# Every second weight piece of a late ring of buffers is loaded from ScalarE's DMA queue

## The chip, the cores and the metric

One Trainium2 chip, eight cores, one launch. All cores run the same program on their own tokens; each reads the whole set of weights, and no core talks to another. The time is that of the slowest core, in microseconds (us) on the device.

## The reference

One layer of a hybrid encoder in float32: eight heads of forgetting attention and eight of gated DeltaNet, fed by one input projection, joined by one output projection, then a SwiGLU feed-forward part, with a LayerNorm after each.

```python
proj = h @ w_in_l
...
out = jnp.concatenate([fo, go.astype(fo.dtype)], axis=-1) @ w_out_l
...
xp = layer_norm(DEEPNORM_ALPHA * xp + mp, ln_mix_g[l], ln_mix_b[l])
...
return (jax.nn.silu(x @ w_gate) * (x @ w_up)) @ w_down
```

256 prompt tokens and 8 x 16 new tokens are worked on; D_MODEL is 2048, D_FF 5632. Each core computes keys and values of the whole prompt, and everything else for its 48 tokens alone (16 new ones, 32 of the prompt).

## The kernel before

The weights are cut into 408 pieces of 128 x 1024 float32 (512 KB), which are used strictly in order: `PIECE_OF[g]` says to which column tile or block piece `g` belongs. Pieces 0 to 111 are the input projection, 112 to 143 the output projection (blocks of eight pieces), 144 to 319 gate and up, and 320 to 407 down.

Each piece goes through four hands. SP (SyncE) loads it into a slot. ScalarE copies it to `w_hi` in float32r (`split_act`, L351), the high part, and VectorE subtracts that from the piece to get `w_lo` (`split_dve`, L358), which counts up the semaphore `w_split`. TensorE then multiplies with both parts (`own_piece`, L411) and counts up `w_used`. There are SPLIT = 4 buffers of high and low parts, so the high part of piece g + 4 waits for `w_used` of g. After a slot's piece is split, the slot is free.

How many slots there are depends on what else needs the memory. Up to piece 91 there are three (the tile `raw`). From `MID_PIECE` = 92 on there are 12, in regions that the mixers no longer need; from `LATE_PIECE` = 112 on there are 19 (`RING_LATE`). The seven new ones, slots 12 to 18 (four in `region_ext`, one in `region_cv`, two in `region_x`), are filled first by pieces 124 to 130. So piece 131 is the first one of the full ring, and from there on piece g takes the slot of piece g - 19. `BEFORE[g]` is the piece that had the slot before. In the trace a slot shows by its tile: `region_vn`, `S`, `kc`, `raw` and so on.

All loads are in one queue, in the order of g, each behind a wait for its slot:

```python
for g in range(PIECES):
    if BEFORE[g] is not None:
        sp.wait_ge(sem("w_split"), BEFORE[g] + 1)
    elif g >= MID_PIECE:
        slot_free(sp, SLOT[g] - RING)
    sp.dma_start(slots[SLOT[g]], d["w"][g]).then_inc(sem(f"w_loaded{SLOT[g]}"), 16)
```

`slot_free` waits for whatever used the region of a new slot. The order on each engine is written out by hand: ScalarE's loop over g evacuates a finished block (`evac_act`, L430), makes the high part of piece g + 4, and then does what is due of mixers, activations or norms. Nothing else stands in SP's queue in the late part but the four stores of the output at the very end.

Of the kernel before, what the change touches and what calls it, by code (L numbers as in the profile page):

```python
# [56 lines left out]
RING, RING_MID, RING_LATE = 3, 12, 19  # L57
SPLIT = 4
# [13 lines left out]
PIECES = len(PIECE_OF)  # L72
# [4 lines left out]
MID_PIECE = LAST_PIECE[B_FQ] + 5  # L77
LATE_PIECE = LAST_PIECE[B_OUT - 1] + 1
SLOT = [g % RING if g < MID_PIECE else (g - MID_PIECE) % RING_MID for g in range(LATE_PIECE)]
LATE_ORDER = [(LATE_PIECE - MID_PIECE + n) % RING_MID for n in range(RING_MID)] + list(range(RING_MID, RING_LATE))  # L80
SLOT += [LATE_ORDER[(g - LATE_PIECE) % RING_LATE] for g in range(LATE_PIECE, PIECES)]
LOADS = [SLOT[:g + 1].count(SLOT[g]) for g in range(PIECES)]
BEFORE = [max((e for e in range(g) if SLOT[e] == SLOT[g]), default=None) for g in range(PIECES)]
TURN_LAG = 2


# [15 lines left out]

G_QC = max(LAST_PIECE[B_GQ + 1] + TURN_LAG + 1, 2 * T_GROW + 2)
G_SILU, G_QK, G_GO, G_ROWS, G_RMS, G_OTURN = (G_QC + n for n in (4, 7, 12, 15, 16, 19))
G_FOX = LAST_PIECE[B_FQ + 1]
G_RMS_FOX = G_FOX + H + 3
G_OTURN_FOX = G_RMS_FOX + 3
G_Z = [LAST_PIECE[B_Z + i] + TURN_LAG for i in range(2)]

# [57 lines left out]
def encoder_layer(nc, d):  # L167
# [3 lines left out]
    def sem(name):  # L171
        if name not in sems:
            sems[name] = top.enter_context(nc.semaphore(name))
        return sems[name]
# [4 lines left out]
    with top:  # L179
# [118 lines left out]
        slots = [raw[:, n, :] for n in range(RING)] + [of_vcb, region_vm[:], region_z[:, H * P:2 * H * P]] + \  # L298
# [45 lines left out]
        def split_act(act, g):  # L344

            if g >= PIECES:
                return
            act.wait_ge(sem(f"w_loaded{SLOT[g]}"), 16 * LOADS[g])
            if g >= SPLIT:
                act.wait_ge(sem("w_used"), g - SPLIT + 1)  # L350
            nc.scalar.activation(w_hi[:, g % SPLIT, :], slots[SLOT[g]], ACT.Copy).then_inc(sem("w_high"), 1)  # L351
# [99 lines left out]
        def weights_sp(sp):  # L451
            for q in range(4):
                sp.dma_start(xn[:, 4 * q:4 * q + 4, :], d["x"][:, 4 * q:4 * q + 4, :]).then_inc(sem(f"x_in{q}"), 16)
            sp.dma_start(vecs[:], d["vecs"]).then_inc(sem("vecs_in"), 16)
            sp.dma_start(wg, d["wg"]).then_inc(sem("wg_in"), 16)
            sp.dma_start(cn[:], d["consts"]).then_inc(sem("consts_in"), 16)
            for g in range(PIECES):
                if BEFORE[g] is not None:
                    sp.wait_ge(sem("w_split"), BEFORE[g] + 1)
                elif g >= MID_PIECE:  # L460
                    slot_free(sp, SLOT[g] - RING)
                sp.dma_start(slots[SLOT[g]], d["w"][g]).then_inc(sem(f"w_loaded{SLOT[g]}"), 16)

        def slot_free(sp, n):


            if n == 0:
                sp.wait_ge(sem("fv_copied"), H)
                for i in range(VT):
                    sp.wait_ge(sem(f"v_stored{i}"), 16 * len(range(i, H, VT)))  # L470
            elif n == 1:
                sp.wait_ge(sem("ss_stored"), 16)
            elif n == 2:
                sp.wait_ge(sem("sp_stored"), 16)
            elif n < 9:
                sp.wait_ge(sem("o_ps"), 1)
            elif n < 14:
                sp.wait_ge(sem("o_ps"), 2)
                sp.wait_ge(sem("fk_stored"), 16)
            else:  # L480
                sp.wait_ge(sem("o_turned"), 2)
# [128 lines left out]
        def entry_act(act):  # L610
            for q in range(4):
                act.wait_ge(sem("ln_centred"), q + 1)
                nc.scalar.activation(sq0[q], xn[:, 4 * q:4 * q + 4, :], ACT.Square).then_inc(sem("ln_sq"), 1)
            act.wait_ge(sem("vecs_in"), 16)
            for q in range(4):
                for k in range(4 * q, 4 * q + 4):
                    act.wait_ge(sem("ln_scaled"), k + 1)
                    nc.scalar.activation(xn[:, k, :], xn[:, k, :], ACT.Identity, bias=vecs[:, 1, k:k + 1])\
                        .then_inc(sem("xn_ready"), 1)

                k = slice(4 * q, 4 * q + 4)
                act.wait_ge(sem("xn_ready"), 4 * q + 4)
                nc.scalar.activation(xs_hi[:, k, :], xn[:, k, 0:KV], ACT.Copy).then_inc(sem("xs_high"), 1)
            act.wait_ge(sem("xst_zero"), 1)
            nc.scalar.activation(xst[:, :, 0:OWN], xn[:, :, PROMPT:], ACT.Copy).then_inc(sem("xst_high"), 1)
# [38 lines left out]
        def gates_act(act):  # L664
            act.wait_ge(sem("small_in"), 16 * 7)
            nc.scalar.activation(ea, alog[:], ACT.Exp)
            act.wait_ge(sem("mag"), 1)
            act_link(act, nc.scalar.activation(mag, mag, ACT.Exp, scale=-1.0))
            nc.scalar.activation(mag, mag, ACT.Ln, bias=1.0).then_inc(sem("lnmag"), 1)
            nc.scalar.activation(beta[:], gate[:, :, 16:24], ACT.Tanh, scale=0.5).then_inc(sem("tanhb"), 1)  # L670
# [773 lines left out]
        AT_ONCE = (B_FFN - 1, BLOCKS - 1)  # L1444
        TURN_AT = {LAST_PIECE[b] + (0 if b in AT_ONCE else TURN_LAG): b for b in range(BLOCKS)}
        SUM_AT = {g + (0 if b in AT_ONCE else TURN_LAG): b for g, b in TURN_AT.items()}
        END_OF = {LAST_PIECE[b]: b for b in range(BLOCKS)}
# [46 lines left out]
        with nc.Block() as block:  # L1494

            @block.sync
            def _(sp):
                weights_sp(sp)
                for i in range(4):
                    sp.wait_ge(sem("y_ready"), i + 1)  # L1500
                    sp.dma_start(quarter(d["o_y"], i), quarter(res2, i)).then_inc(sem("y_stored"), 16)
                sp.wait_ge(sem("y_stored"), 16 * 4)
# [62 lines left out]
            @block.scalar  # L1565
            def _(act):
                entry_act(act)
                for g in range(SPLIT):
                    split_act(act, g)
                gates_act(act)  # L1570
                steps = {T_SUMS: sums_act, T_V0: v0_act, T_V1B: v1b_act, T_STATE: state_act, T_GROW: grow_act}
                own_steps = {G_SILU - 1: q_act, G_RMS: lambda act: rms_act(act, 0), G_OTURN + 1: mix_act,
                             G_RMS_FOX: lambda act: rms_act(act, 1), G_OTURN_FOX + 1: mst_act}
                own_steps |= {g: lambda act, i=i: z_act(act, i) for i, g in enumerate(G_Z)}

                def tick(t):
                    if t in steps:
                        steps[t](act)
                    if T_KTURN <= t <= T_KTURN + H:
                        kturn_act(act, t - T_KTURN)  # L1580
                    if T_VTURN <= t <= T_VTURN + H:
                        vturn_act(act, t - T_VTURN)
                    if T_A <= t <= T_AS:
                        a_act(act, t - T_A)
                    if t == T_SOLVE + 2 * (LEVELS - 2):
                        for g in range(H // 2):
                            t_turn_act(act, g)
                    if T_FV <= t < T_FV + H:
                        fv_act(act, t - T_FV)
                    if t < FKT:  # L1590
                        tanh_act(act, t)

                def attend(h):
                    if 2 <= h < H + 2:
                        pturn_act(act, h - 2)
                    if 0 <= h < H:
                        probs_act(act, h)
                for g in range(PIECES):
                    if g in END_OF:
                        evac_act(act, END_OF[g])  # L1600
                    split_act(act, g + SPLIT)
                    b = TURN_AT.get(g, BLOCKS)
                    if b < B_OUT:
                        queries_act(act, b)
                    elif B_FFN <= b < B_DOWN and (b - B_FFN) % 2 == 0:
                        ffn_act(act, b)
                    if g in TILE_END:
                        evac_tile_act(act, TILE_END[g])
                    if tick_at(g) is not None:
                        tick(tick_at(g))  # L1610
                    attend(g - G_FOX)
                    if g in own_steps:
                        own_steps[g](act)
                    if g == LAST_PIECE[B_FFN - 1]:
                        row_square_act(act, res, 0)
                        x1_high_act(act)
                row_square_act(act, res2, 1)
# [145 lines left out]
```

## Time and profile before

| | us |
|---|---|
| median of 3 runs | 943.79 (941.71 to 982.9) |
| span of the profiled execution, slowest core (2) | 937.7 |
| spans of all eight cores | 929.6 to 937.7 |
| VectorE / ScalarE busy in it | 706.3 / 526.4 |
| TensorE matmuls / weight loads busy in it | 787.2 / 615.6 |
| data moved by the DMA engines of the core | 224.38 MB |

The span is from the first to the last instruction of that core. The profiled execution has no other time on record; the median of the runs is 6.1 us above its span. A DMA share of 1.00 means that all 16 DMA engines of the core had a packet in work all the time. SPq is SP's queue: its rows are the DMA issues, with the time that the issuing engine spent in each.

### The profile page before, as it was taken

The page shows a single profiled execution, that of the slowest core. Times are in us where ns is not written, and L with a number is a line of the kernel's source. Part 1 is how long each engine was busy: PE and PEld are TensorE (multiplying, and loading weights), DVE is VectorE, ACT ScalarE, POOL GpSimd, SP SyncE. Part 2 cuts the span into 40 slices and gives each one's busy share as a digit, 9 for nine tenths or more (in the row PEclk, how much of TensorE's full clock was granted, in tenths as well). Part 3 has the DMA queues.
Part 4 walks back from the last instruction along what each step waited for, and adds up shares of the span by engine and source line. Part 5 has one row for each costly group of instructions (what it writes and reads, how often), then busy time and mean ns, then how long its engine had stood idle before and what let it go on. Part 6 is the DMA issues. An engine that isn't in the chain of part 4 may idle for free.

```text
span 937.7 us, 11530 instructions; the slowest of 8 cores (929.6 to 937.7 us)
## 1 busy us (share of the span) xinstructions
PE 787.2 (84%) x4331; PEld 615.6 (66%) x4331; DVE 706.3 (75%) x940; ACT 526.4 (56%) x723; POOL 29.9 (3%) x48
## 2 busy tenths in 40 slices
PE   2589999999998998889787899787787778787775
PEld 1389999999888997746565666455454545454443
DVE  5957789875995347466699899878787878777776
ACT  1455654542343444344587687767767766666663
POOL 2000010100000004000000000000000000000000
PEclk9679999999999998969899799999999999999999
DMA  8034553363554448793599999999999999999992
GB/s 250 26 97 139 171 176 129 128 190 100 182 183 139 126 130 233 228 313 118 161 317 337 319 330 331 327 328 327 325 327 335 323 336 314 337 323 340 323 338 115
DMA packets 61895, 224.38 MB, mean 239 GB/s; under 512 B 7232, under 2 KB 7904, under 8 KB 61584
## 3 DMA queue, kind: packets, MB, share of 16 engines
q1 hardware_dynamic: 60336, 218.61, 72.3%
q0 software_dynamic: 1504, 5.04, 1.8%
q8 instruction: 34, 0.56, 0.2%
q14 instruction: 21, 0.17, 0.1%
HBM read 219.87 MB, written 3.76 MB: 238 GB/s over the span
## 4 chain that ended last, share of the span: by engine, by line
PE 37%; DMA 37%; DVE 19%; ACT 5%; issue 2%; SPq 0%; ACTq 0%; DVEq 0%
PE bank L380 20%; DVE w_lo L358 11%; DMA raw<-in_w 9%; DMA region_ext<-in_w 6%; PE bank L411 4%; DMA region_vn<-in_w 4%; DMA region_z<-in_w 4%; ACT w_hi L351 4%; DMA region_cv<-in_w 2%; DMA region_x<-in_w 2%; DMA region_vm<-in_w 2%; DMA region_t<-in_w 2%; DMA kc<-in_w 2%; DMA vcb<-in_w 2%; DMA region_x<-in_x 1%
## 5 line engine op out<-in xcount | busy, mean ns | idle before, releaser
L358 DVE TENSOR_TENSOR w_lo<-raw,w_hi 128x1024 fp32r<-128x1024 f32 x146 | 176.6, 1221 | 105.1 <-ACT w_hi L351 104.6
L411 PE MATMUL bank<-w_hi,xst 128*128 128x512 f32 x448 | 199.2, 445 | 49.2 <-DVE w_lo L358 43.4
L351 ACT ACTIVATE w_hi<-raw 128x1024 fp32r<-128x1024 f32 x146 | 152.5, 1054 | 138.5 <-PE bank L380 68.7
L380 PE MATMUL bank<-xs,w_hi 128*128 128x272 f32 x1024 | 200.7, 294 | 0.6 <-ACT region_x L1486 0.6
L411 PE MATMUL bank<-w_lo,xst 128*128 128x512 f32 x448 | 180.9, 404 | 0.0
L411 PEld LDWEIGHTS bank<-w_hi,xst 128*128 128x128 f32 x448 | 87.0, 194 | 118.4 <-DVE w_lo L358 82.5
L380 PEld LDWEIGHTS bank<-xs,w_hi 128*128 128x128 f32 x1024 | 163.5, 191 | 1.5 <-ACT region_x L1486 0.8
L380 PE MATMUL bank<-xs,w_lo 128*128 128x272 f32 x512 | 149.4, 292 | 0.0
L411 PE MATMUL bank<-w_hi,xs 128*128 128x512 f32 x240 | 104.3, 434 | 28.6 <-DVE w_lo L358 24.4
L380 PEld LDWEIGHTS bank<-xs,w_lo 128*128 128x128 f32 x512 | 97.6, 191 | 0.0
L411 PEld LDWEIGHTS bank<-w_lo,xst 128*128 128x128 f32 x448 | 87.6, 195 | 12.1
L411 PE MATMUL bank<-w_lo,xs 128*128 128x512 f32 x240 | 95.4, 397 | 0.0
L411 PEld LDWEIGHTS bank<-w_hi,xs 128*128 128x128 f32 x240 | 45.5, 190 | 68.0 <-DVE w_lo L358 35.5
L358 DVE TENSOR_TENSOR w_lo<-region_ext,w_hi 128x1024 fp32r<-128x1024 f32 x60 | 72.5, 1223 | 12.2 <-ACT w_hi L351 11.2
L351 ACT ACTIVATE w_hi<-region_ext 128x1024 fp32r<-128x1024 f32 x60 | 62.6, 1056 | 22.1 <-DMA region_ext<-in_w 18.8
L411 PEld LDWEIGHTS bank<-w_lo,xs 128*128 128x128 f32 x240 | 45.8, 191 | 6.7
L358 DVE TENSOR_TENSOR w_lo<-region_t,w_hi 128x1024 fp32r<-128x1024 f32 x35 | 42.3, 1221 | 8.5 <-ACT w_hi L351 8.0
L358 DVE TENSOR_TENSOR w_lo<-region_vn,w_hi 128x1024 fp32r<-128x1024 f32 x34 | 41.3, 1223 | 9.6 <-ACT w_hi L351 9.2
L358 DVE TENSOR_TENSOR w_lo<-region_x,w_hi 128x1024 fp32r<-128x1024 f32 x30 | 36.4, 1224 | 10.0 <-ACT w_hi L351 9.8
L351 ACT ACTIVATE w_hi<-region_t 128x1024 fp32r<-128x1024 f32 x35 | 36.8, 1056 | 12.5 <-DMA region_t<-in_w 9.0
L351 ACT ACTIVATE w_hi<-region_vn 128x1024 fp32r<-128x1024 f32 x34 | 35.6, 1055 | 11.2 <-DMA region_vn<-in_w 9.9
L436 PEld LDWEIGHTS bank<-cn,region_a 128*128 128x128 f32 x272 | 35.6, 195 | 7.2 <-ACT region_a L430 4.6
(330 smaller groups left out, 1040.8 us busy)
## 6 DMA issues: line engine op xcount, KB each, us to landing
raw<-in_w SPq DMA_DIRECT2D x146, 512.0 KB, 4.9
region_ext<-in_w SPq DMA_DIRECT2D x60, 512.0 KB, 19.2
region_t<-in_w SPq DMA_DIRECT2D x35, 512.0 KB, 18.7
region_vn<-in_w SPq DMA_DIRECT2D x34, 512.0 KB, 18.8
region_x<-in_w SPq DMA_DIRECT2D x30, 512.0 KB, 19.0
vcb<-in_w SPq DMA_DIRECT2D x18, 512.0 KB, 18.9
region_vm<-in_w SPq DMA_DIRECT2D x18, 512.0 KB, 19.0
region_z<-in_w SPq DMA_DIRECT2D x18, 512.0 KB, 18.4
```

Of the source, the lines that this page charges most:

```text
L351: nc.scalar.activation(w_hi[:, g % SPLIT, :], slots[SLOT[g]], ACT.Copy).then_inc(sem("w_high"), 1)
L358: nc.vector.tensor_tensor(w_lo[:, g % SPLIT, :], slots[SLOT[g]], w_hi[:, g % SPLIT, :], ALU.subtract)\
L380: last = nc.tensor.matmul(bank[tile % 2][:, 0:KV], w[:, g % SPLIT, c], x[:, k, :], start=(k == 0 and j == 0), stop=(k == KD - 1 and j == 2))
L411: last = nc.tensor.matmul(bank[b % 2][:, :], rows[:, k, :], w[:, g % SPLIT, c], start=(k == 0 and w is w_hi), stop=(g == LAST_PIECE[b] and ...
L436: last = nc.tensor.matmul(bank[b % 2][:, i * 96:(i + 1) * 96], ev(b)[:, i * P:(i + 1) * P], const("fold"), start=True, stop=True)
```

## The change

Pieces from `ACT_PIECE` = 131 on with an odd number are issued by ScalarE, on its own DMA queue; all others stay with SP. The loading code is moved into `load_piece`, which is the same for either queue: the wait for the slot, then the DMA. ScalarE calls it through `load_next_act` behind the high part of piece g + SPLIT, with e = g + SPLIT - 2; `NEXT[e]` is the piece that takes the slot of e. So in ScalarE's order the load of piece e + 19 stands behind the high part of e + 2, and waits for `w_split` of e.

```diff
+NEXT = {BEFORE[g]: g for g in range(PIECES) if BEFORE[g] is not None}
+ACT_PIECE = LATE_PIECE + RING_LATE
...
             for g in range(PIECES):
-                if BEFORE[g] is not None:
-                    sp.wait_ge(sem("w_split"), BEFORE[g] + 1)
-                elif g >= MID_PIECE:
-                    slot_free(sp, SLOT[g] - RING)
-                sp.dma_start(slots[SLOT[g]], d["w"][g]).then_inc(sem(f"w_loaded{SLOT[g]}"), 16)
+                if g < ACT_PIECE or g % 2 == 0:
+                    load_piece(sp, g)
+
+        def load_piece(queue, g):
+
+            if BEFORE[g] is not None:
+                queue.wait_ge(sem("w_split"), BEFORE[g] + 1)
+            elif g >= MID_PIECE:
+                slot_free(queue, SLOT[g] - RING)
+            queue.dma_start(slots[SLOT[g]], d["w"][g]).then_inc(sem(f"w_loaded{SLOT[g]}"), 16)
+
+        def load_next_act(act, e):
+
+            g = NEXT.get(e, 0)
+            if g >= ACT_PIECE and g % 2:
+                load_piece(act, g)
...
                     split_act(act, g + SPLIT)
+                    load_next_act(act, g + SPLIT - 2)
```

On ScalarE before, from the high part of piece 113 to that of 118 (slots 9, 10, 11 and 0 to 2; L1324 is the scaling of the attention output, L430 an evacuation, L1488 and L1146 belong to the DeltaNet gate):

```order
L351 ACTIVATE w_hi<-region_vn 128x1024 [waits w_used,w_loaded9]
L351 ACTIVATE w_hi<-S0 128x1024 [waits w_used,w_loaded10]
L1324 ACTIVATE xs<-bank7,nw 128x8x48 [waits xs_zero,o_turned]
L430 ACTIVATE region_a<-bank1 128x512 [waits turned,w_used]
L351 ACTIVATE w_hi<-kc 128x1024 [waits w_used,w_loaded11]
L351 ACTIVATE w_hi<-raw 128x1024 [waits w_used,w_loaded0]
L351 ACTIVATE w_hi<-raw 128x1024 [waits w_used,w_loaded1]
L1488 ACTIVATE dec<-bank1 128x192 [waits turned]
L1146 ACTIVATE region_x<-dec 128x192 [waits acc_free]
L351 ACTIVATE w_hi<-raw 128x1024 [waits w_used,w_loaded2]
```

The same place in the changed kernel, where the first two loads of this queue, pieces 131 and 133, stand (line numbers are 13 higher past the new functions, 2 higher ahead of them):

```order
L353 ACTIVATE w_hi<-region_vn 128x1024 [waits w_used,w_loaded9]
L353 ACTIVATE w_hi<-S0 128x1024 [waits w_used,w_loaded10]
L469 DMA region_vn<-in_w 128x1024 [waits w_split]
L1337 ACTIVATE xs<-bank7,nw 128x8x48 [waits xs_zero,o_turned]
L432 ACTIVATE region_a<-bank1 128x512 [waits turned,w_used]
L353 ACTIVATE w_hi<-kc 128x1024 [waits w_used,w_loaded11]
L353 ACTIVATE w_hi<-raw 128x1024 [waits w_used,w_loaded0]
L469 DMA S0<-in_w 128x1024 [waits w_split]
L353 ACTIVATE w_hi<-raw 128x1024 [waits w_used,w_loaded1]
L1501 ACTIVATE dec<-bank1 128x192 [waits turned]
L1159 ACTIVATE region_x<-dec 128x192 [waits acc_free]
L353 ACTIVATE w_hi<-raw 128x1024 [waits w_used,w_loaded2]
```

The load of piece 131 comes between the high part of piece 114 and the scaling; from here on every second high part has a load behind it, with a wait for a split.

On SP before, from the first fills of the new slots (pieces 124 to 130) on:

```order
L462 DMA region_ext<-in_w 128x1024 [waits fk_stored,o_ps] x4
L462 DMA region_cv<-in_w 128x1024 [waits fk_stored,o_ps]
L462 DMA region_x<-in_w 128x1024 [waits o_turned] x2
L462 DMA region_vn<-in_w 128x1024 [waits w_split] x2
L462 DMA S0<-in_w 128x1024 [waits w_split]
L462 DMA kc<-in_w 128x1024 [waits w_split]
L462 DMA raw<-in_w 128x1024 [waits w_split] x3
L462 DMA vcb<-in_w 128x1024 [waits w_split]
```

In the changed kernel:

```order
L469 DMA region_ext<-in_w 128x1024 [waits fk_stored,o_ps] x4
L469 DMA region_cv<-in_w 128x1024 [waits fk_stored,o_ps]
L469 DMA region_x<-in_w 128x1024 [waits o_turned] x2
L469 DMA region_vn<-in_w 128x1024 [waits w_split]
L469 DMA kc<-in_w 128x1024 [waits w_split]
L469 DMA raw<-in_w 128x1024 [waits w_split]
L469 DMA vcb<-in_w 128x1024 [waits w_split]
L469 DMA region_z<-in_w 128x1024 [waits w_split]
```

The seven first fills stay on SP; behind them only every second piece is left (the second half of `region_vn`, `kc`, one of `raw`, `vcb`), so the pieces in SP's queue are two apart.

## Rows read from the trace of the kernel before

**Rows 1.** The page: busy time of each engine; the span in 40 slices.

```profile
PE 787.2 (84%) x4331; PEld 615.6 (66%) x4331; DVE 706.3 (75%) x940; ACT 526.4 (56%) x723; POOL 29.9 (3%) x48
...
DMA  8034553363554448793599999999999999999992
GB/s 250 26 97 139 171 176 129 128 190 100 182 183 139 126 130 233 228 313 118 161 317 337 319 330 331 327 328 327 325 327 335 323 336 314 337 323 340 323 338 115
```

**Rows 2.** Stretches of core 2: busy us (instructions), clock, DMA share, GB/s.

```profile
480.00:540.00 60.00, 49.34 (x211) 37.20 (x209) 53.97 (x76) 42.80 (x53) 0.00 (x0) 0.89 1.00 329
540.00:560.00 20.00, 18.95 (x83) 13.65 (x84) 19.93 (x21) 17.64 (x21) 0.00 (x0) 1.00 1.00 331
560.00:600.00 40.00, 35.58 (x151) 23.81 (x149) 36.21 (x37) 31.04 (x34) 0.00 (x0) 1.00 1.00 332
600.00:920.00 320.00, 249.02 (x954) 156.41 (x953) 253.88 (x237) 221.98 (x228) 0.00 (x0) 0.99 1.00 329
```

**Rows 3.** Who waited for whom, 600 to 920 us: us, times, longest.

```profile
ACT w_hi L351 <- DMA region_ext<-in_w: 17.1, 33, 1.1
...
ACT w_hi L351 <- DMA S<-in_w: 4.5, 10, 0.9
ACT w_hi L351 <- PE bank L411: 2.3, 3, 1.1
```

**Rows 4.** Instructions in order of time, from 462 us: start, us, what.

```profile
462.95 2.60 SPq L462 DMA_DIRECT2D region_ext<-in_w  x4
463.60 1.21 DVE L358 TENSOR_TENSOR w_lo<-region_vn,w_hi 128x1024 fp32r<-128x1024 f32 x1
...
466.91 1.06 ACT L351 ACTIVATE w_hi<-S 128x1024 fp32r<-128x1024 f32 x1 [6.02 <-PE bank L411]
...
467.20 1.33 SPq L462 DMA_DIRECT2D region_vn<-in_w  x2
...
488.73 1.99 ACT L351 ACTIVATE w_hi<-region_x 128x1024 fp32r<-128x1024 f32 x2
```

**Rows 5.** SP's issues of weights, 60 to 380 us: duration in ns, min/median/max.

```profile
L462 SPq DMA_DIRECT2D raw<-in_w x85: 327/328/737, 68.6 to 375.4; - x85
...
DMA to landing us min/median/max: 3.2/4.1/8.3
```

**Rows 6.** The same line, 600 to 900 us (two of eleven slot tiles).

```profile
L462 SPq DMA_DIRECT2D region_ext<-in_w x40: 433/1226/4061, 603.6 to 881.8; - x40
L462 SPq DMA_DIRECT2D raw<-in_w x30: 535/1270/3850, 621.8 to 898.9; - x30
...
DMA to landing us min/median/max: 17.1/19.3/22.3
```

**Rows 7.** Stretches of 5 us, core 2, and below it core 3.

```profile
470.00:475.00 5.00, 5.00 (x27) 4.21 (x27) 3.64 (x4) 3.83 (x7) 0.00 (x0) 1.00 1.04 299
905.00:910.00 5.00, 4.22 (x15) 2.31 (x14) 4.04 (x4) 3.38 (x4) 0.00 (x0) 1.00 1.01 324
910.00:915.00 5.00, 3.91 (x15) 2.24 (x15) 4.02 (x4) 3.51 (x5) 0.00 (x0) 1.00 0.99 359
915.00:920.00 5.00, 4.54 (x17) 2.50 (x16) 4.90 (x5) 4.27 (x5) 0.00 (x0) 1.00 0.94 386
...
915.00:920.00 5.00, 3.98 (x18) 2.32 (x17) 1.88 (x3) 1.07 (x2) 0.00 (x0) 1.00 0.01 2
```

**Rows 8.** The page's groups: the two instructions that split a piece.

```profile
L358 DVE TENSOR_TENSOR w_lo<-region_ext,w_hi 128x1024 fp32r<-128x1024 f32 x60 | 72.5, 1223 | 12.2 <-ACT w_hi L351 11.2
L351 ACT ACTIVATE w_hi<-region_ext 128x1024 fp32r<-128x1024 f32 x60 | 62.6, 1056 | 22.1 <-DMA region_ext<-in_w 18.8
```

**Rows 9.** The end of the chain that ended last.

```profile
902.95 16.83 DMA region_z<-in_w
919.80 1.07 ACT w_hi L351
920.90 1.24 DVE w_lo L358
922.18 1.20 PE bank L411 x4
```

## The prediction

> **What bounds the kernel now.** I read the page first: the span, then the slices of the DMA line against those of the engines [rows 1]. The first half of the span is not short of bandwidth (slices at 3 to 8 tenths); from about slice 20 on the DMA engines are at nine tenths or more to the end, while PE, DVE and ACT stand at six to eight tenths. The stretches say it in numbers [rows 2]: from 480 us to 920 us the DMA share is 1.00 at 329 to 332 GB/s in every one. In the first of them VectorE is nearly full as well (54.0 of 60 us, then 19.93 of 20); after about 570 us it is not (254 of 320 us), and the wait lists show ScalarE waiting for the weights themselves: eleven rows from 17.1 us down to 4.5 us, one for each tile that is a slot, 95 us in 187 waits, against 2.3 us in which it waited for TensorE [rows 3]. So the late part goes at the pace of the weights. Pieces 124 to 407, which are 284 x 524,288 B = 148.9 MB, pass between 463 us, where the SP queue is let into the new slots [rows 4], and 920 us: 326 GB/s, or 1.6 us a piece.
>
> The next question is why the stream goes at 329 GB/s, because a second queue helps only if the first one is the limit. SP's issue takes 0.328 us when few pieces are under way (85 issues before 380 us, landing after 4.1 us) [rows 5]. Late in the kernel it takes 1.2 to 1.3 us in the median and up to 4.1, and a piece lands 19.3 us after its issue began [rows 6]; in the SP rows of the trace one issue follows the other with no gap. That is not the price of making an issue, which the early rows give. It is a queue that is full: 19.3 us / 1.6 us = 12 pieces are under way, and the thirteenth waits until room is made. And the width behind the queue is shared: while all eight cores stream, this core gets 329 GB/s; as the others finish, core 2 gets 359 and then 386 GB/s (core 3 moves 2 GB/s by then), out of the same single queue [rows 7]. The single queue can therefore carry 386 GB/s. What holds it at 329 is what the other cores take.
>
> **Step 1, the bytes.** The change moves no byte and adds none. 277 pieces are loaded from number 131 on; 139 of them (the odd ones) go to ScalarE's queue, 138 stay. Gain or loss here is only by the rate with two queues in flight, which no row shows. Bounds: the lowest rate at a full DMA share, 299 GB/s at 470 us, and the highest before core 3 is quiet, 359 GB/s at 910 us [rows 7]. I take 329, unchanged, as it is the mean over 320 us of exactly this traffic. Term: 0. The ends: 145.2 MB at 300 GB/s instead of 329 is 484 - 441 = +43 us; at 359 it is 441 - 404 = -37 us.
>
> **Step 2, SP.** It loses 139 issues. Nothing but weights stands in its queue until the four output stores. Its time in an issue is waiting for room, and what it fed stays fed. With 19 slots, each queue can own nine or ten; one or two are being split, so at most 8 or 9 pieces are under way in either queue, fewer than the 12 at which SP was held up. So I expect both queues to find room, SP to wait for splits instead, issues to fall back to 0.33 us, and the sum under way to rise from 12 to some 16 or 17. A piece then takes longer to land, 16.5 x 1.6 = 26 us instead of 19.3. This costs nothing, since the slot that it fills is needed only 19 pieces = 30 us later. Term: 0.
>
> **Step 3, ScalarE.** It gains 139 issues and 139 waits. An issue costs its sequencer 0.33 us if the queue has room, 46 us in all. In 600 to 920 us ScalarE is busy 222 of 320 us [rows 2] for 201 pieces, 1.10 us a piece, so a pair of pieces takes 2.21 us and the stream brings a pair in 3.19 us: 0.98 us are free, and 0.33 fit in. The cover is thinnest in 540 to 560 us, where it is busy 17.64 of 20 us: eight issues at 0.33 are 2.6 us against 2.36 free. That stage would run some tenths of a us behind, but there pieces already lie landed (VectorE, not the stream, is last), and the stream stays full. The issue stands behind the split of the piece two before the one whose high part was just issued. High part 1.06 us, subtract 1.22 us [rows 8]: where pieces come every 1.6 us, the subtract of piece e is over 2.3 us after e landed, and ScalarE reaches its wait 3.2 us after, when piece e + 2 has landed. The wait is met. Where VectorE is last (480 to 570 us) it may hold ScalarE for up to one subtract, 1.2 us; queued behind it are the next high part and sometimes an evacuation (the copy of a finished bank), and VectorE has the high parts of e + 1 and e + 2 still to work on, 2.4 us, so it does not run dry. Term: 0; from 0 to +2 us.
>
> **Step 4, where the ACT queue starts.** Piece 131 was issued by SP at 467.2 us [rows 4], behind seven first fills. On ScalarE it comes after the high part of piece 114, at 466.9 us in the trace, and its condition (split of 112) is met by 464.8 us: the same moment within 1 us. It now shares the engines with pieces 127 to 130, which land later, by at most the four pieces that get in between, 6.4 us. Seven first fills at 1.6 us from 463 us on have landed by about 475 us, so piece 130 comes by 482 us at the latest; its high part, the second of the region_x pair, begins at 489.7 us [rows 4]. Term: 0.
>
> **Step 5, the end.** Before, the last piece has nothing behind it; the chain goes from the landing at 919.8 us over a high part, a subtract and the last matmuls to the closing LayerNorm [rows 9]. With two queues taking turns, pieces 406 and 407 land together, so one more high part lies between landing and end: 1.06 us, bounded by 0 and a subtract, 1.22. Term: +1.1 us.
>
> **Sum.** Span 937.7 + 1.1 = 938.8 us. The profiled execution has no time of its own on record beside its span; the median of the runs shown, 943.8, is 6.1 us above that span, and I keep the difference: **944.9, say 945 us**. A measurement of this kernel can hardly tell less than 2%, 19 us, from no change. That is 4% of the 441 us that the 277 pieces take: the rate would have to fall below 316 GB/s or rise above 344.
>
> **Rival A, slower: ScalarE held at its issue.** The engine that makes the high parts of every piece would stand, as SP stands now, in an issue that waits for room. Place: from 570 us on. Price: SP's late median, 1.3 us, against 0.98 free, 0.3 us a pair, x 139 = +44 us, 989 us. It decides from a mean of 0.98 us per issue, and passes 2% at 1.12. For it: SP's 1.27 us and its 4.1 us maxima [rows 6], if the room is one for both queues. Against it: the slots allow each queue fewer than 12; and it limits itself, since a late ScalarE frees slots late, the queue gets shorter and the issue is quick again. Then a part is given back, and half the price is 967 us. By a rule of the Trainium skill (Perfetto Trace Analysis, Per-engine timelines, HWDGE) the issuing sequencers share one descriptor generator, which is locked for one issue at a time, and the profiled window begins with the wait for that lock; by that rule ScalarE's issue would wait whenever SP's is held up, and this rival is what comes of it. No row here shows two issuers at once.
>
> **Rival B, slower: the two streams cost rate.** With two pieces interleaved on each DMA engine the memory gives 300 GB/s as at 470 us: +43 us, 988 us. Against it: the rate is 329 to 332 GB/s in all four stretches [rows 2], whatever the slots and engines beside it, and the two pieces in flight lie next to each other in memory. Nothing here shows two loading queues at once, so it keeps a chance.
>
> **Rival C, faster: SP's queue was the limit.** If the solid row of issues on SP were the bound, two issuers would lift the rate until something else binds: at 359 GB/s -37 us, 908 us, with VectorE still inside its time (254 us of work in a stretch of 293). The Trainium skill (Perfetto Trace Analysis, DMA Optimizations, with What "DMA-bound" means) says to suspect descriptor generation where the issuing track is solid with issues, and to spread them over engines; by that rule the time would be the 908 us of this rival. Against it: the DMA share is 1.00 and not below, the same issue takes 0.33 us when there is room, and the same queue carried 386 GB/s.
>
> **How the numbers follow.** My case, no change that can be told: 0.83, with its own range of 939 to 952 us (the runs' own spread, 0 to 2 us of step 3, a percent of rate either way at most). Rival A 0.07, of which 0.02 stays within 2%; rival B 0.05; rival C 0.05. The range 933 to 962 leaves out C and the bodies of A and B. Faster 0.05, within 2% 0.85, slower 0.10.
>
> **What would show it.** In the changed kernel: DMA share 1.00 and 325 to 333 GB/s from 480 to 920 us; ACT issue rows near 0.33 us (rival A: about 1 us or more); SP's issues down from 1.3 us towards 0.33; time to landing up to 24 to 28 us (if it stays at 19, the room is shared and step 2 is wrong); ScalarE still waiting for weights after 570 us; the last two pieces landing within half a us. I am wrong if the rate leaves 316 to 344 GB/s, or if ScalarE's waits for weights vanish while the stream's share falls below 0.95.

## The result

| | before | changed |
|---|---|---|
| median of 20 runs, us | 944.3 | 946.3 (942.35 to 949.93) |
| ratio | 1 | 1.003, 95% interval 1.0017 to 1.0043 |
| span of the slowest core in the profiled execution | 937.7 | 940.5 |

The forecast was 945 us, with a range of 933 to 962 and no change beyond 2%. The measured ratio is a small loss, 0.3% or 2.8 us, outside its own noise and far inside the 2%. The ratio leaves out two slow executions of the kernel before (982.9 and 958.9 us); it is not that of the medians, which differ by 2.0 us.

### The profile page after: what moved, and what is told of

Its sections match the earlier page's. It is cut to its first block, busy times and chain, and to the rows that moved or that the text cites. A ratio compares the mean times of both kernels' runs of the same rounds, so it can differ in the third digit from the quotient of the medians.

```text
span 940.2 us, 11530 instructions; the slowest of 8 cores (932.7 to 940.5 us)
## 1 busy us (share of the span) xinstructions
PE 788.6 (84%) x4331; PEld 615.1 (65%) x4331; DVE 705.1 (75%) x940; ACT 523.9 (56%) x723; POOL 29.9 (3%) x48
## 4 chain that ended last, share of the span: by engine, by line
DMA 41%; PE 36%; DVE 16%; ACT 5%; issue 1%; SPq 0%; ACTq 0%; DVEq 0%
PE bank L382 20%; DMA region_z<-in_w 12%; DMA vcb<-in_w 12%; DVE w_lo L360 9%; DMA region_t<-in_w 6%; DMA region_vm<-in_w 5%; PE bank L413 4%; ACT w_hi L353 3%; DMA region_ext<-in_w 3%; DMA raw<-in_w 2%; PE bank L943 1%; DMA region_x<-in_x 1%; PE bank L959 1%; DVE region_t L970 1%; DVE region_z L595 1%
## 5 line engine op out<-in xcount | busy, mean ns | idle before, releaser
L360 DVE TENSOR_TENSOR w_lo<-raw,w_hi 128x1024 fp32r<-128x1024 f32 x146 | 176.1, 1221 | 101.3 <-ACT w_hi L353 101.1
L413 PE MATMUL bank<-w_hi,xst 128*128 128x512 f32 x448 | 198.8, 444 | 48.0 <-DVE w_lo L360 42.2
L353 ACT ACTIVATE w_hi<-raw 128x1024 fp32r<-128x1024 f32 x146 | 152.2, 1054 | 135.5 <-PE bank L382 66.1
L382 PE MATMUL bank<-xs,w_hi 128*128 128x272 f32 x1024 | 198.2, 292 | 0.6 <-ACT region_x L1499 0.6
L413 PE MATMUL bank<-w_lo,xst 128*128 128x512 f32 x448 | 179.8, 401 | 0.0
L413 PEld LDWEIGHTS bank<-w_hi,xst 128*128 128x128 f32 x448 | 86.6, 193 | 117.9 <-DVE w_lo L360 79.5
L382 PEld LDWEIGHTS bank<-xs,w_hi 128*128 128x128 f32 x1024 | 161.3, 188 | 1.4 <-ACT region_x L1499 0.8
L413 PE MATMUL bank<-w_hi,xs 128*128 128x512 f32 x240 | 105.0, 437 | 29.1 <-DVE w_lo L360 24.5
L413 PE MATMUL bank<-w_lo,xs 128*128 128x512 f32 x240 | 96.3, 401 | 0.0
L413 PEld LDWEIGHTS bank<-w_lo,xst 128*128 128x128 f32 x448 | 86.9, 194 | 11.9
L413 PEld LDWEIGHTS bank<-w_hi,xs 128*128 128x128 f32 x240 | 46.1, 192 | 67.3 <-DVE w_lo L360 34.3
L360 DVE TENSOR_TENSOR w_lo<-region_ext,w_hi 128x1024 fp32r<-128x1024 f32 x60 | 72.6, 1224 | 17.6 <-ACT w_hi L353 16.6
L353 ACT ACTIVATE w_hi<-region_ext 128x1024 fp32r<-128x1024 f32 x60 | 62.4, 1055 | 26.5 <-DMA region_ext<-in_w 25.7
L360 DVE TENSOR_TENSOR w_lo<-region_vn,w_hi 128x1024 fp32r<-128x1024 f32 x34 | 41.2, 1222 | 13.4 <-ACT w_hi L353 13.4
L413 PEld LDWEIGHTS bank<-w_lo,xs 128*128 128x128 f32 x240 | 46.3, 193 | 6.9
L360 DVE TENSOR_TENSOR w_lo<-region_t,w_hi 128x1024 fp32r<-128x1024 f32 x35 | 42.3, 1222 | 9.7 <-ACT w_hi L353 9.6
L353 ACT ACTIVATE w_hi<-region_t 128x1024 fp32r<-128x1024 f32 x35 | 36.6, 1055 | 15.1 <-DMA region_t<-in_w 11.2
L353 ACT ACTIVATE w_hi<-region_vn 128x1024 fp32r<-128x1024 f32 x34 | 35.3, 1053 | 15.0 <-DMA region_vn<-in_w 10.5
L360 DVE TENSOR_TENSOR w_lo<-region_x,w_hi 128x1024 fp32r<-128x1024 f32 x30 | 36.2, 1222 | 8.0 <-ACT w_hi L353 7.8
```

The costliest lines, as they stand in the source:

```text
L360: nc.vector.tensor_tensor(w_lo[:, g % SPLIT, :], slots[SLOT[g]], w_hi[:, g % SPLIT, :], ALU.subtract)\
L382: last = nc.tensor.matmul(bank[tile % 2][:, 0:KV], w[:, g % SPLIT, c], x[:, k, :], start=(k == 0 and j == 0), stop=(k == KD - 1 and j == 2))
L413: last = nc.tensor.matmul(bank[b % 2][:, :], rows[:, k, :], w[:, g % SPLIT, c], start=(k == 0 and w is w_hi), stop=(g == LAST_PIECE[b] and ...
```

## The profile after

All views are of core 4 of the changed kernel, the slowest of that execution. Lines are 2 (L353, L360, L413) or more (L469) higher. First the late part in stretches, to be laid beside [rows 2]:

```profile
480.00:540.00 60.00, 49.14 (x212) 36.91 (x211) 54.63 (x76) 43.49 (x53) 0.00 (x0) 0.91 1.00 329
540.00:560.00 20.00, 18.87 (x82) 13.48 (x83) 19.88 (x21) 17.11 (x21) 0.00 (x0) 1.00 1.00 338
560.00:600.00 40.00, 34.15 (x145) 22.40 (x143) 34.28 (x35) 29.13 (x32) 0.00 (x0) 1.00 1.00 328
600.00:920.00 320.00, 247.66 (x952) 155.20 (x951) 246.75 (x235) 211.08 (x226) 0.00 (x0) 0.99 0.99 329
```

The DMA share is still 0.99 to 1.00 and the rate 328 to 338 GB/s. The stream was not made faster, nor did it run dry. ScalarE's and VectorE's busy times are those of before within 7%.

The issues themselves, 600 to 900 us (answering [rows 5, 6]): duration in ns as min/median/max; ACTq is ScalarE's queue.

```profile
L469 ACTq DMA_DIRECT2D region_ext<-in_w x19: 334/334/351, 600.4 to 877.0; - x19
L469 SPq DMA_DIRECT2D region_ext<-in_w x19: 327/328/328, 601.3 to 874.6; - x19
...
DMA to landing us min/median/max: 21.9/24.9/29.9
```

Both engines now pay 0.33 us for every issue, with a maximum of 0.35 in these rows. SP's 1.2 to 1.3 us in the median and 4.1 at the most are gone: neither queue is full. The time to landing rose from 19.3 to 24.9 us, or 15.6 pieces under way at 1.6 us. The DMA view of the same core parts the two queues (last column: us to landing):

```profile
region_ext<-in_w SPq DMA_DIRECT2D x32, 512.0 KB, 28.0
region_ext<-in_w ACTq DMA_DIRECT2D x28, 512.0 KB, 23.1
```

SP's pieces take 28 us and ScalarE's 23: ScalarE issues later, behind its two high parts, so its queue is the shorter one. On this core that changes the order in which pieces land. The issues from 893 us on, pieces 404 and 405 (same columns):

```profile
vcb<-in_w SPq DMA_DIRECT2D x1, 512.0 KB, 27.1
...
region_vm<-in_w ACTq DMA_DIRECT2D x1, 512.0 KB, 22.3
```

Piece 404 was issued at 893.27 us and landed at 920.4; piece 405 was issued at 896.49 us, 3.2 us later, and landed at 918.8, 1.6 us earlier. From 600 to 900 us every odd piece of this core lands ahead of the even one before it, by 2.3 us in the median. It is so on five of the eight cores (1, 2, 3, 4 and 6); on cores 0, 5 and 7 the order is kept. ScalarE's waits, 600 to 920 us (answering [rows 3]; us, times, longest):

```profile
ACT w_hi L353 <- DMA region_ext<-in_w: 19.0, 19, 1.5
...
ACT w_hi L353 <- DMA region_z<-in_w: 4.6, 5, 1.5
...
ACT w_hi L353 <- PE bank L413: 0.9, 1, 0.9
```

Eleven rows for the eleven tiles add up to 108 us in 98 waits, where it was 95 us in 176 (the prediction's 187 is a miscount of the same rows). Little more than half as many waits, each twice as long. All 98 are for even pieces: once the even one is there, the odd one behind it is too, so for ScalarE pieces come two at a time. The five cores where odd pieces overtake have 96 to 99 waits each, none for an odd piece; the other three have 107 to 152. The end shows the same. ScalarE in order of time, from 917 us:

```profile
920.43 1.06 ACT L353 ACTIVATE w_hi<-vcb 128x1024 fp32r<-128x1024 f32 x1 [0.45 <-DMA vcb<-in_w]
921.40 1.05 ACT L353 ACTIVATE w_hi<-region_vm 128x1024 fp32r<-128x1024 f32 x1
922.35 1.04 ACT L353 ACTIVATE w_hi<-region_z 128x1024 fp32r<-128x1024 f32 x1
923.29 1.04 ACT L353 ACTIVATE w_hi<-region_t 128x1024 fp32r<-128x1024 f32 x1
```

It waits for piece 404 (vcb); 405, 406 and 407 follow without a wait. The chain that ended last goes through the same landing (answering [rows 9]):

```profile
893.27 27.14 DMA vcb<-in_w
920.43 1.07 ACT w_hi L353
...
922.80 4.61 PE bank L413 x16
```

Where there were 17.9 us from that landing to the end (937.7 - 919.8), there are now 20.1. To take this from all cores I took the end of each core's last weight packet from the DMA records; from there to the span's end it is 17.7 us in the mean before and 18.8 in the changed kernel.

## The experiments

The ratios below are to the kernel before, run on the same chip in turn (about 939 to 941 us there).

### Where do the 2.8 us lie: the end, the rate, or ScalarE?

**e1_end_on_sp** leaves the last 19 pieces, 389 to 407, all to SP.

```diff
-                if g < ACT_PIECE or g % 2 == 0:
+                if g < ACT_PIECE or g % 2 == 0 or g >= 389:
...
-            if g >= ACT_PIECE and g % 2:
+            if ACT_PIECE <= g < 389 and g % 2:
```

> The changed kernel, but the last 19 pieces (389 to 407) are all issued by SP again; 129 odd pieces stay on ScalarE's queue. Theory 1 (the extra time is at the end, where the last two pieces land together): the time from the last landing to the end falls back from 18.8 us (mean of the cores) to the 17.7 us of before, and the ratio to before is 1.000 to 1.001. Theory 2 (the stream itself runs a little slower with two queues, 327.9 GB/s against 328.7 from 480 to 900 us): the end falls back but the landing of the last piece stays late, ratio 1.001 to 1.003. Theory 3 (ScalarE loses time to its issues): nothing comes back, 1.003.

940.5 us, ratio 1.0019 (1.0007 to 1.0030). From the last landing to the end the cores took 17.7 us in the mean, as before. The mean span of all cores over its 12 runs is 932.0 us, against 931.8 us in 22 runs of the kernel before: in the mean of the cores 129 issues on ScalarE and a stream in two queues cost 0.2 us, give or take 0.9. What is left is in the slowest core (938.4 us against 936.8 in the mean of the runs), which I cannot place.

**e5_two_queues_short** keeps two queues and takes away the depth.

```diff
-                queue.wait_ge(sem("w_split"), BEFORE[g] + 1)
+                queue.wait_ge(sem("w_split"), (BEFORE[g] if g < 200 else g - 12) + 1)
...
-            if g >= ACT_PIECE and g % 2:
+            if ACT_PIECE <= g < 200 and g % 2:
                 load_piece(act, g)
+            g = e + 12
+            if 200 <= g < PIECES and g % 2:
+                load_piece(act, g)
```

> The changed kernel with the depth taken back: from piece 200 on a load waits for the split of piece g - 12 (ScalarE's again two high parts behind it), so both queues together hold about 10 to 11 pieces instead of 16. If the small loss of rate (a quarter of a per cent in the stream) comes from the longer queue, the ratio to before falls to 1.001 (only the end is left); if it comes from two queues taking turns on each DMA engine, it stays at 1.002 to 1.003. A piece lands after 15 to 17 us. If ScalarE, now close behind, ever starves the stream, the DMA share falls below 0.99 and the ratio goes above 1.005.

942.7 us, ratio 1.0026 (1.0005 to 1.0047), landing after 16.2 us, share 0.99 to 1.00. The depth makes no difference that can be told; the interval is too wide to split a tenth of a per cent.

**e8_before_again** and **e9_change_again** are the two kernels once more, for their traces on this chip.

> The kernel before, unchanged, once more, for its trace on the chip of these runs: 328 to 331 GB/s from 480 to 900 us, 17.7 us from the last landing to the end.

> The changed kernel, unchanged, once more, for the same: a rate lower than that of the kernel before by 0.2 to 0.4%, 18.5 to 19 us from the last landing to the end, if these two differences are real and not chance of one execution.

937.6 us and 944.4 us, one time each. From 480 to 900 us the cores moved 330.9 GB/s (kernel before) and 330.6 (changed) in the mean, and the stream from the issue of piece 124 to the last landing took 455.3 and 455.9 us. In the first pair of traces it had been 328.7 and 327.9 GB/s, and 457.8 and 460.3 us. The rate was 0.1% lower and not the 0.2 to 0.4% that I expected, so most of the quarter of a per cent in the first pair did not repeat. That does not make the rest chance. The stream was longer with two queues wherever traces of one chip can be compared: 456.1 us in e1 against 454.4 (e4) and 455.5 (e2) with one queue, and 460.9 in e10 against 456.4 in e11. These are single executions of kernels that differ in more than the number of queues; a cost of 0.6 us or a little more in the stream is neither shown nor excluded.

The end is in both pairs: 17.7 and 18.8, then 17.7 and 18.2 us (18.5 to 19 were expected). For the whole change, unlike e1, the loss is in the mean of the eight cores too: 933.5 and 937.5 us in the first pair, 931.4 and 934.5 in the second. Of these 4.0 and 3.1 us the stream has 2.5 and 0.6, the end 1.1 and 0.5, and 0.4 and 2.0 lie ahead of piece 124, where the two kernels do the same.

**e7_short_start** uses ScalarE's queue for the last pieces alone.

```diff
-ACT_PIECE = LATE_PIECE + RING_LATE
+ACT_PIECE = 371
```

> The changed kernel with ScalarE's queue used only from piece 371 on (19 odd pieces, the last 60 us); the other half of the first experiment. If all of the loss is at the end: from the last landing to the end 18.8 us against 17.7, ratio 1.001, and the stream before it runs as before. Together with the first experiment's ratio (1.0019 with the end taken back) the two should add up to the 1.003 of the whole change.

945.5 us, ratio 1.0063 (1.0041 to 1.0085): my expectation of 1.001 failed, and a seventh of the change (19 odd pieces of 139) cost twice what the whole one did. The stream is unhurt (454.9 us, 330.8 GB/s), but from the last landing to the end it is 23.1 us. ScalarE in order of time on core 1, the slowest:

```profile
907.55 2.01 ACT L353 ACTIVATE w_hi<-region_ext 128x1024 fp32r<-128x1024 f32 x2 [1.48 <-DMA region_ext<-in_w]
911.39 1.06 ACT L353 ACTIVATE w_hi<-region_cv 128x1024 fp32r<-128x1024 f32 x1 [1.83 <-DMA region_cv<-in_w]
...
914.27 1.06 ACT L353 ACTIVATE w_hi<-region_x 128x1024 fp32r<-128x1024 f32 x1 [0.87 <-DMA region_x<-in_w]
915.23 1.99 ACT L353 ACTIVATE w_hi<-region_vn 128x1024 fp32r<-128x1024 f32 x2
```

The wait ahead of 911.4 us is for piece 394 (region_cv), and the one ahead of 914.3 for 396 (the second of region_x), both even; 395 between them was there already. After that ScalarE waits for no weight again: the last twelve high parts run on to 926.9 us. When piece 371 was the first in ScalarE's empty queue, SP's held a dozen pieces. The odd ones overtook them: on core 1 piece 371 landed at 847.1 us and piece 370 at 875.2, and ScalarE's queue had landed its last piece 5 to 7 us before SP's did, on every core. Pieces are used strictly in order, so a late even piece held up everything behind it, and that work was left over at the end. Where ScalarE's queue starts at number 131 the odd pieces are ahead by 2.5 us at most in the median of a core, and the last landings of the two queues are 0.4 to 1.3 us apart.

This run also answers whether a full queue of one engine holds the other's issues. On core 2:

```profile
835.90 4.97 SPq L469 DMA_DIRECT2D region_t<-in_w  x1
840.13 0.34 ACTq L469 DMA_DIRECT2D region_x<-in_w  x1
```

SP stood in one issue from 835.90 to 840.87 us, waiting for room; inside it ScalarE made an issue in 0.34 us. Over the eight cores, 35 of ScalarE's issues lie wholly inside a prolonged one of SP, and none took more than 0.39 us.

### Rival A: what if ScalarE is held at its issue?

**e2_all_on_act** puts all 277 pieces on ScalarE's queue.

```diff
-                if g < ACT_PIECE or g % 2 == 0:
+                if g < ACT_PIECE:
...
-            if g >= ACT_PIECE and g % 2:
+            if g >= ACT_PIECE:
```

> All 277 pieces from 131 on are issued by ScalarE, none by SP, two pieces behind the split as in the change. This forces rival A: one queue again holds everything, and if its room is what SP ran into (12 pieces under way), ScalarE is now the one held up. If the room belongs to the queue: ScalarE's issues take 1 us and more in part, and its cover (0.98 us a pair, 0.49 us a piece) is used up. Without any give-back, 1.3 us an issue would be +0.8 us x 277 = +220 us, 1165 us. With the give-back that the prediction argued for (a late ScalarE frees slots late, so the queue gets shorter), issues settle near 0.5 to 0.8 us, the DMA share stays at 0.97 to 1.00 and the time is 943 to 965 us. If the room does not belong to the queue but to SP alone: issues of 0.33 us, ratio 1.000 to 1.003.

945.7 us, ratio 1.0066 (1.0043 to 1.0088). Its issues and its stretch (core 7):

```profile
L469 ACTq DMA_DIRECT2D raw<-in_w x30: 444/1228/3272, 621.8 to 897.3; - x30
...
DMA to landing us min/median/max: 16.4/19.1/21.6
```

```profile
600.00:900.00 300.00, 237.70 (x904) 157.53 (x903) 234.59 (x224) 206.67 (x214) 0.00 (x0) 0.94 1.00 330
```

So ScalarE was held just as SP had been: 1.2 us in the median, 3.3 at the most in this row (4.9 in that of region_ext), 19.1 us to landing. The issues did not settle at the 0.5 to 0.8 us that I expected. The room belongs to a queue, and either engine that fills one is held. Yet the stream did not suffer (330 GB/s, share 1.00), because high parts already handed to ScalarE run on while its queue waits (from 600 to 700 us its issue rows add up to 83 us, and for 59 of them an ACTIVATE ran at the same time), and a full queue means that the stream has all it can take. What it costs is the end, 20.7 us from the last landing in the mean of the cores against 17.7: loaded pieces had piled up. In the chain of core 7 the last 20.4 us of matmuls have no landing between them any more:

```profile
909.81 20.41 PE bank L413 x72
```

**e11_all_act_short** is the same with the wait of e5, so that the queue does not fill.

```diff
-                queue.wait_ge(sem("w_split"), BEFORE[g] + 1)
+                queue.wait_ge(sem("w_split"), (BEFORE[g] if g < 200 else g - 12) + 1)
...
-            if g >= ACT_PIECE and g % 2:
+            if ACT_PIECE <= g < 200:
                 load_piece(act, g)
+            g = e + 12
+            if 200 <= g < PIECES:
+                load_piece(act, g)
```

> All 277 pieces on ScalarE's queue as in the second experiment, but from piece 200 on a load waits for the split of piece g - 12, so that at most 10 to 11 pieces are under way and the queue does not fill. If the 1.35 us of an issue there was waiting for room: issues of 0.33 us, and the time falls from 1.0066 to 1.000 to 1.002, since in one queue the last pieces land in order. If 277 issues on ScalarE cost something by themselves (0.33 us x 277 = 91 us of its sequencer), it stays at 1.005 or more.

940.4 us, ratio 0.9996 (0.998 to 1.0013), and from the last landing to the end 17.9 us. The issues:

```profile
L469 ACTq DMA_DIRECT2D raw<-in_w x19: 334/334/335, 600.5 to 781.0; - x19
...
DMA to landing us min/median/max: 14.6/15.9/16.9
```

0.334 us each at 15.9 us to landing, some 10 pieces under way: the 1.2 us were waiting for room, and 277 issues on ScalarE cost nothing that can be measured, as long as they find it.

### The lag of two pieces

**e3_no_lag** and **e10_lag_one** move the load up by two places, and by one.

```diff
-                    load_next_act(act, g + SPLIT - 2)
+                    load_next_act(act, g + SPLIT)          # e3_no_lag
+                    load_next_act(act, g + SPLIT - 1)      # e10_lag_one
```

> The changed kernel, but ScalarE's load stands directly behind the high part of the same piece whose slot it takes, so it waits for a whole subtract, 1.22 us, before every second high part. The stage is bound by the stream: ScalarE needs 2.21 + 1.3 + 0.33 = 3.8 us a pair against 3.19 us, so it would no longer keep up: +0.65 us x 139 = +90 us if it does not overlap at all, 1035 us; if the wait overlaps with the idle time that ScalarE has before each landing, as step 3 holds, the excess is smaller. Theory that the lag of two pieces does nothing because everything hides behind the stream: 1.003 as the change. I expect between 1.01 and 1.06.

1096.4 us, ratio 1.1667 (1.1641 to 1.1692): slower as expected, but far more than the +90 us that I had as the most. Core 5, ScalarE and then VectorE in order of time:

```profile
701.18 2.01 ACT L353 ACTIVATE w_hi<-region_t 128x1024 fp32r<-128x1024 f32 x2 [1.91 <-DVE w_lo L360]
704.66 0.33 ACTq L469 DMA_DIRECT2D region_t<-in_w  x1
...
705.59 2.00 ACT L353 ACTIVATE w_hi<-region_ext 128x1024 fp32r<-128x1024 f32 x2
709.07 0.33 ACTq L469 DMA_DIRECT2D region_ext<-in_w  x1
```

```profile
702.27 2.36 DVE L360 TENSOR_TENSOR w_lo<-region_t,w_hi 128x1024 fp32r<-128x1024 f32 x2 [1.56 <-ACT w_hi L353]
706.67 2.36 DVE L360 TENSOR_TENSOR w_lo<-region_ext,w_hi 128x1024 fp32r<-128x1024 f32 x2 [2.04 <-ACT w_hi L353]
```

Two high parts, then a stop until both subtracts are done (704.63 us), the load, and only then the next two. That is 4.4 us from 701.18 to 705.59, where an evacuation (0.6 us) lies between, and 3.9 us to the next pair, where none does; my 3.8 had no evacuation in it. The stretch gives the mean: 250 GB/s x 300 us / 524,288 B = 143 pieces, 4.19 us a pair, 1.0 us over the stream's 3.19, x 139 = +139 us. The other 18 us are at the end, 35.5 us from the last landing against 17.7: pieces lay landed and ScalarE was behind. TensorE now has pauses between its pieces, and its granted clock in this stretch is 0.81 in the mean, so it ran at 1.2 instead of 2.4 GHz for part of it; in the kernel before it was 0.99 [rows 2]:

```profile
600.00:900.00 300.00, 220.86 (x716) 146.98 (x714) 178.37 (x179) 154.46 (x171) 0.00 (x0) 0.81 0.82 250
```

> The changed kernel with the load one high part behind the split of its slot instead of two. After the high part of e + 1 is issued, the subtract of e ends 2.3 us after e landed, and e + 1 lands 1.6 us after it and takes 1.06 us: the wait for the subtract lies inside the high part's own run. Step 3 says that this is still free: ratio 1.003 to 1.006. If pieces land in pairs, as they do with two queues, high(e + 1) directly follows high(e), ends 2.1 us after landing, and the wait adds 0.2 us plus what follows: still under the 0.98 us of cover. With no lag it was 1.167; a ratio above 1.02 here would say that the second piece of lag is needed too.

943.6 us, ratio 1.0039 (1.0017 to 1.0061), share 1.00 at 330 GB/s. One piece of lag is enough; whether the second adds anything can't be told from 1.0039 against 1.003. ScalarE is held 21.0 us by subtracts in 24 waits between 600 and 800 us, and the rate stays.

### Is it the stream that bounds?

**e4_one_queue_short** leaves one queue and takes away its depth.

```diff
-                    sp.wait_ge(sem("w_split"), BEFORE[g] + 1)
+                    sp.wait_ge(sem("w_split"), (BEFORE[g] if g < 200 else g - 10) + 1)
```

> The kernel before with one queue, but from piece 200 on SP waits for the split of piece g - 10 instead of g - 19, so at most 8 or 9 pieces are under way. If the full queue was only a symptom (the prediction): SP's issue falls to 0.33 us, a piece lands after 12 to 14 us instead of 19.3, DMA share 1.00, 329 GB/s, ratio 0.998 to 1.003. If the depth of the queue carried the rate: the share or the rate falls and the ratio is above 1.01. If a long queue costs rate (one reading of 327.9 against 328.7 GB/s with 16 under way): a rate slightly above 328.7 and a ratio of 0.998 to 1.000.

941.1 us, ratio 1.0008 (0.9993 to 1.0023). The issues, 600 to 900 us, and the stretch (core 1):

```profile
L462 SPq DMA_DIRECT2D raw<-in_w x29: 327/328/328, 599.8 to 873.1; - x29
...
DMA to landing us min/median/max: 12.0/13.5/14.7
```

```profile
600.00:900.00 300.00, 236.39 (x904) 149.02 (x902) 238.69 (x223) 209.28 (x216) 0.00 (x0) 0.98 1.00 330
```

SP is free four fifths of the time (0.33 of 1.6 us), 8.4 pieces are under way instead of 12, and the rate is the same. So neither SP's issues nor the depth carried the rate.

**e6_half_bytes** loads only half of every odd piece from 131 on. The other half of the slot keeps old data, so the kernel computes something else; the number of issues, splits and matmuls is the same.

```diff
-                sp.dma_start(slots[SLOT[g]], d["w"][g]).then_inc(...)
+                n = PW // 2 if g >= 131 and g % 2 else PW
+                sp.dma_start(slots[SLOT[g]][:, 0:n], d["w"][g][:, 0:n]).then_inc(...)
```

> The kernel before, but of every odd piece from 131 on only the first half (512 of 1024 columns) is loaded; the other half of its slot holds old data, so the result is another one. 139 x 262,144 B = 36.4 MB less. If the stream sets the pace of the late part, taking a quarter of its bytes away saves up to 36.4 MB at 330 GB/s = 110 us, until VectorE binds, which works 254 us in every 320 us: of the 441 us of these pieces some 350 to 365 us remain, so the time falls by 75 to 90 us, to 850 to 865 us, and ScalarE's waits for weights shrink to little. If issuing were the limit (rival C: SP's solid row of issues), the number of issues is the same and the time stays near 939 us.

853.5 us, ratio 0.908 (0.905 to 0.911). Core 0, 600 to 800 us:

```profile
600.00:800.00 200.00, 189.58 (x807) 132.35 (x806) 198.64 (x201) 175.80 (x190) 0.00 (x0) 1.00 1.01 325
```

VectorE is now busy 198.6 of 200 us. It is the next bound, 88 us below the stream.

## Why the prediction was right, and what of it was not

The forecast, 945 us and no change beyond 2%, held (946.3), although its sum had +1.1 us and the ratio gives +2.8; and it called less than 2% hardly measurable, where the interval came out at 0.26% in all. The 6.1 us that it added to get from the profiled span to the median came out at 5.8 (946.3 - 940.5). Of these about 2 us lie between the slowest span and the time in every execution on record; the rest is that the profiled execution of the changed kernel was the fastest of 20 (942.35 us), so that this part of the sum came right by luck. By its steps:

- **What bounds.** Shown. A quarter of the late bytes off gives 88 us at an equal number of issues (e6); SP's solid row of issues can be taken away at no change of rate (e4). Rival C is dead: the change itself removed that row and the rate stayed. That it is the other cores that hold the stream at 329 GB/s rests on [rows 7] alone; no run varied it. The advice of the Trainium skill (Perfetto Trace Analysis, DMA Optimizations) to balance DMAs over engines is tied there to descriptor generation being the bottleneck, as opposed to actual DMA time. This trace does not bear out that reading of the solid track: the DMA share was 1.00, and the track was solid because the queue was full.
- **Step 1, the bytes.** Right within what a single trace can tell. The rate with two queues was 0.25% lower in the first pair of traces and 0.1% in the second, 2.5 and 0.6 us of stream; whether the term is 0 or some tenths of a per cent stays open. Rival B, with its 300 GB/s and +43 us, is dead.
- **Step 2, SP.** Right in mechanism and size: issues of 0.33 us on both queues, 24.9 us to landing (24 to 28 were named, 26 worked out). That the room belongs to one queue was a guess in the prediction; e2 against the changed kernel and the held issues of e7 show it.
- **Step 3, ScalarE.** Right: 0. Its issues cost 0.33 us, and the mean of the cores is 0.2 us longer, give or take 0.9, with 129 of them (e1). One of its statements is stronger than it needed to be: half of the lag would have done (e10), and none of it not (e3).
- **Step 4, the start.** Right: piece 131 was issued by ScalarE at 466.0 us (core 4), where SP had issued it at 467.2 (core 2).
- **Step 5, the end.** The size was right: +1.1 us is what the cores show in the mean in the first pair of traces (18.8 against 17.7), and twice the second's (18.2). That more than one piece can be split at once when the stream ends was right too, but the picture of two queues taking turns was not. "Within half a us" holds on three cores of eight; the others have 0.6 to 1.3. And in the slowest core it is not the last pair but piece 404 that the chain ends on, with three high parts behind it. On five cores the queues did not take turns in order: odd pieces landed 1.4 to 2.5 us (medians) ahead of the even ones before them, so the end waits for an even piece. What the sum lacked is that two queues can be out of step, which e7 shows at its worst, +5.4 us.
- **Rival A** did not occur in the change: ScalarE's issues took 0.37 us at the most from 600 to 900 us, and SP's full queue did not hold them in e7. Right in it was that an engine is held when it fills its own queue; the price was wrong by far. Forced by giving ScalarE all 277 pieces, it cost 6 us (e2) and not 44 or 22, because a held queue does not stop what ScalarE has in hand, and because the hold comes only while the stream is full.

Of the 2.8 us measured some 1 us is thus accounted for by the end: e1 takes the ratio from 1.003 to 1.0019, though the two intervals overlap. The cause of the other 0.2% stays open. In e1 it appears in the slowest core and not in the mean of the cores; in the two pairs of traces of the whole change a part of it is in the stream of all cores. Whether two queues cost a little rate, or make the cores share the memory less evenly, no run here tells from chance.

## What to carry to other kernels

An issue row that has grown long can be a full queue and not a slow issuer: before splitting it over engines, compare it with the same row where little is under way, and look at the DMA share and the highest rate that the same queue reached elsewhere. If a compute engine is to issue loads, let it wait only for what is finished a whole piece ago, and keep its queue from filling. Pieces that are used in strict order belong in one queue, at least at the end; two queues that are out of step leave work over when the last byte is in. Two queues that each keep their order need not keep it between them.

## What the runs showed of the hardware

- The room that holds up an issuer belongs to its queue: at 12 pieces of 512 KB under way in one queue issues grow from 0.33 to 1.2 us (SP before, ScalarE in e2), with 10 in one queue (e11) or about 16 in two (the change) they do not. The rule of the Trainium skill (Perfetto Trace Analysis, Per-engine timelines, HWDGE) that the issuing sequencers share one generator, locked for one issue at a time, gave Rival A its chance. The traces do not show one issue waiting for another: in the change, after 480 us, 271 of ScalarE's issues on the eight cores overlap one of SP, and none of them took more than 0.373 us instead of 0.334, SP's no more than 0.331 instead of 0.328. Nor was a hold passed on: in e7 35 issues of ScalarE lie inside prolonged ones of SP, 0.39 us at the most.
- An ACTIVATE in hand goes on while ScalarE's queue is held at an issue: in e2 (core 7) ScalarE's issue rows add up to 83 us between 600 and 700 us, 59 of them under a running ACTIVATE, and over 600 to 900 us it was still busy 207 of 300 us.
- The stream's rate did not visibly depend on how much was under way: 329 to 331 GB/s with 8.4 pieces (e4), 10 (e5, e11), 12 (before) and 15.6 (the change).
- Two queues of one core keep no order between them: with about 7 pieces under way in ScalarE's queue and 8 in SP's, a piece issued 3.2 us after another landed 1.6 us before it (core 4 of the change); with an empty queue started beside a full one, a piece landed in 9 us beside 26 (e7).
